# Expert items of 88 slots, and transposes placed singly between 512-column products

## The diff under test

The slots of an item go from 128 to 88 (`SL`), which is set against a mean of 66 tokens per expert. So the stationary operands of the products have 88 columns, their outputs 88 partitions, and the copies and splits of the turned blocks take 4 x 88 instead of 512 elements per partition (`blocks`). Gathers and scatters move 88 rows. The limits from which the passes are counted go from 128 and 256 to 88 and 176.

The four transposes of a group's activated products no longer stand in a row after the gate's second chunk: one follows each three products of that chunk. The eight of the gathered rows no longer stand in a row after the up projection's second chunk: two stand within each three products of that chunk, one before and one after the third. What these transposes wait for is waited for at the start of the chunk.

```diff
+SL = 88
...
-            link(v.tensor_scalar(cnt[:, 8:9], cnt[:, 0:1], 128.5, 1.0, ALU.is_gt, ALU.add))
-            link(v.scalar_tensor_tensor(cnt[:, 9:10], cnt[:, 0:1], 256.5, cnt[:, 8:9], ALU.is_gt, ALU.add))
+            link(v.tensor_scalar(cnt[:, 8:9], cnt[:, 0:1], SL + 0.5, 1.0, ALU.is_gt, ALU.add))
+            link(v.scalar_tensor_tensor(cnt[:, 9:10], cnt[:, 0:1], 2 * SL + 0.5, cnt[:, 8:9], ALU.is_gt, ALU.add))
...
+        def blocks(tile):
+
+            return tile.rearrange("p (k s) -> p k s", s=128)[:, :, 0:SL]
...
-                nc.scalar.activation(actT_h, PS[:, 4, :], ACT.Copy).then_inc(aTh_done, 1)
+                nc.scalar.activation(blocks(actT_h), blocks(PS[:, 4, :]), ACT.Copy).then_inc(aTh_done, 1)
...
-                v.tensor_tensor(actT_l, PS[:, 4, :], actT_h.bitcast(F32), ALU.subtract).then_inc(aTl_done, 1)
+                v.tensor_tensor(blocks(actT_l), blocks(PS[:, 4, :]), blocks(actT_h.bitcast(F32)), ALU.subtract).then_inc(aTl_done, 1)
...
-            def turn_operands(it):
+            def turn_block(k):
+                return nc.tensor.transpose(PS[:, 4, 128 * k:128 * k + SL], aam[:, 128 * k:128 * k + 128],
+                                           con[0:SL, C_ID:C_ID + SL])
+
+            def operand_block(h, k):
+                return nc.tensor.transpose(PS[:, 5 + h, 128 * k:128 * k + SL],
+                                           gx[:, 512 * h + 128 * k:512 * h + 128 * k + 128],
+                                           con[0:SL, C_ID:C_ID + SL])
...
-            def up(c, s, bank, turns, done=None):
+            def up(c, s, bank, turns, done=None, turned=None, fetched=None):
 
                 ready(c + s, turns)
+                if turned is not None:
+                    pe.wait_ge(aa_done, turned + 1)
+                if fetched is not None:
+                    pe.wait_ge(gx_in, 16 * fetched)
                 for k in range(4):
...
-                    ins = mm(PS[:, bank, :], gh[:, 128 * kk:128 * kk + 128], wh, start=kk == 0, stop=False)
+                    ins = mm(PS[0:SL, bank, :], gh[:, 128 * kk:128 * kk + SL], wh, start=kk == 0, stop=False)
                     if k == 0:
                         ins.then_inc(chunk_begun, 1)
-                    mm(PS[:, bank, :], gh[:, 128 * kk:128 * kk + 128], wl, start=False, stop=False)
-                    ins = mm(PS[:, bank, :], gl[:, 128 * kk:128 * kk + 128], wh, start=False, stop=kk == 7)
+                    mm(PS[0:SL, bank, :], gh[:, 128 * kk:128 * kk + SL], wl, start=False, stop=False)
+                    if fetched is not None:
+                        operand_block(k // 2, 2 * (k % 2))
+                    ins = mm(PS[0:SL, bank, :], gl[:, 128 * kk:128 * kk + SL], wh, start=False, stop=kk == 7)
+                    if turned is not None:
+                        back = turn_block(k)
+                        if k == 3:
+                            back.then_inc(aT_ready, 1)
+                    if fetched is not None:
+                        half = operand_block(k // 2, 2 * (k % 2) + 1)
+                        if k % 2:
+                            half.then_inc(gT_ready, 1)
...
                 up(c, 0, 2, g)
-                up(c, 1, 2, g, g_ready)
-                turn(m - 1)
+                up(c, 1, 2, g, g_ready, turned=m - 1)
...
-                up(c + 2, 1, 3, g, u_rdy)
+                up(c + 2, 1, 3, g, u_rdy, fetched=None if new else fetch)
                 if second and not rows:
                     turn_sel(it)
-                if fetch is not None and not new:
-                    turn_operands(fetch)
```

More of the change, by code:

```diff
@@ L211, in program @@
         m1, m2 = con[0:24, C_M1:C_M1 + 1], con[0:24, C_M2:C_M2 + 1]
-        iota = con[0:TT, C_IOTA:C_IOTA + 128]
+        iota = con[0:TT, C_IOTA:C_IOTA + SL]
         iota8 = con[0:TT, C_IOTA:C_IOTA + 8]
@@ L215, in program @@
         row1 = con[0:TT, C_ROW:C_ROW + 3]
-        slot1 = con[:, C_SLOT:C_SLOT + 1]
+        slot1 = con[0:SL, C_SLOT:C_SLOT + 1]
         zt = z[:, :].rearrange("p (t c) -> p t c", c=T)
@@ L275, in program @@
         z_skip = (LINE - z_at) % 512 // 4
-        gx = z[:, 3072 + z_skip:3072 + z_skip + D]
+        gx = z[0:SL, 3072 + z_skip:3072 + z_skip + D]
         hsum = scr[0:TT, 960:960 + 3 * D].rearrange("p (t f) -> p t f", t=3)
@@ L281, in program @@
         yrow = nc.dram_tensor("expert_rows", (NROW, D), F32, kind="Internal").ap()
-        ys = z[:, 4096 + z_skip:4096 + z_skip + D]
+        ys = z[0:SL, 4096 + z_skip:4096 + z_skip + D]
         gh, gl = xh[:, 64:64 + D], xl[:, 0:D]
[L284 to L288, removed]
+        yh, yl = xh[0:SL, 64 + D:64 + 2 * D], xl[0:SL, D:2 * D]
+        sel = ph[0:TT, 0:2, :].rearrange("p a t -> p (a t)")[:, 0:3 * SL].rearrange("p (i s) -> p i s", i=3)
+        selT = pl[0:SL, 0, :]
+        sgm, aam = z[0:SL, z_skip:z_skip + 512], z[0:SL, z_skip + 512:z_skip + 1024]
         rt = z[0:TT, 1600:2200]
@@ L295, in program @@
         rg = sb("rg", [TT, 3, 2 + ITEMS])
-        srs = sb("srs", [128, 1])
+        srs = sb("srs", [SL, 1])
         passes = sb("passes", [1, 2], I32)
-        gidx = sb("gidx", [128, 1], U32)
-        sidx = sb("sidx", [128, 1], U32)
-        gone = sb("gone", [128, 1])
+        gidx = sb("gidx", [SL, 1], U32)
+        sidx = sb("sidx", [SL, 1], U32)
+        gone = sb("gone", [SL, 1])
         idx = nc.alloc_sbuf_tensor_at("idx", [TT, 3, 8], U32, offset=z_at + 1904 * 4)
@@ L865, in gathered @@
                 act.wait_ge(gath_ready, 1)
-                nc.scalar.activation(gx[:, 0:512], PS[:, 5, :], ACT.Copy).then_inc(gx_left, 1)
+                nc.scalar.activation(gx[:, 0:512], PS[0:SL, 5, :], ACT.Copy).then_inc(gx_left, 1)
             def turned(it):
@@ L871, in turned @@
                     act.wait_ge(gT_ready, it * 2 + i + 1)
-                    nc.scalar.activation(gh[:, 512 * i:512 * i + 512], PS[:, 5 + i, :], ACT.Copy).then_inc(gh_done, 1)
+                    nc.scalar.activation(blocks(gh[:, 512 * i:512 * i + 512]), blocks(PS[:, 5 + i, :]), ACT.Copy).then_inc(gh_done, 1)
             def gate(m):
                 act.wait_ge(g_ready, m + 1)
-                nc.scalar.activation(sgm, PS[:, 2, :], ACT.Silu, scale=srs[:, 0:1]).then_inc(sg_done, 1)
+                nc.scalar.activation(sgm, PS[0:SL, 2, :], ACT.Silu, scale=srs[:, 0:1]).then_inc(sg_done, 1)
             def hi(m):
                 act.wait_ge(aT_ready, m + 1)
-                nc.scalar.activation(actT_h, PS[:, 4, :], ACT.Copy).then_inc(aTh_done, 1)
+                nc.scalar.activation(blocks(actT_h), blocks(PS[:, 4, :]), ACT.Copy).then_inc(aTh_done, 1)
             def hi_half(m, i):
@@ L885, in hi_half @@
                 cols = slice(256 * i, 256 * i + 256)
-                nc.scalar.activation(actT_h[:, cols], PS[:, 4, cols], ACT.Copy).then_inc(aTh_done, 1)
+                nc.scalar.activation(blocks(actT_h[:, cols]), blocks(PS[:, 4, cols]), ACT.Copy).then_inc(aTh_done, 1)
             def row_outputs(it):
@@ L892, in row_outputs @@
                 for i in range(2):
-                    nc.scalar.activation(ys[:, 512 * i:512 * i + 512], PS[:, i, :], ACT.Copy,
-                                         scale=sgate[:, 0:1]).then_inc(ys_done, 1)
+                    nc.scalar.activation(ys[:, 512 * i:512 * i + 512], PS[0:SL, i, :], ACT.Copy,
+                                         scale=sgate[0:SL, 0:1]).then_inc(ys_done, 1)
             def group(g, m, back=None, fetch=None, tail=False):
@@ L952, in moe_act @@
                 act.wait_ge(*((y_ready, last + 1) if i else (y_left, 1)))
-                nc.scalar.activation(yh[:, 512 * i:512 * i + 512], PS[:, i, :], ACT.Copy,
-                                     scale=sgate[:, 0:1]).then_inc(yh_done, 1)
+                nc.scalar.activation(yh[:, 512 * i:512 * i + 512], PS[0:SL, i, :], ACT.Copy,
+                                     scale=sgate[0:SL, 0:1]).then_inc(yh_done, 1)
             cast(b + 5 + AHEAD, last * 7 + 6)
@@ L1324, in moe_dve @@
             for ps in range(1, 3):
-                v.tensor_scalar(posm[:, :, NE * ps:NE * ps + NE], posm[:, :, 0:NE], -128.0 * ps, None,
+                v.tensor_scalar(posm[:, :, NE * ps:NE * ps + NE], posm[:, :, 0:NE], -float(SL * ps), None,
                                 ALU.add).then_inc(dve_chain, 1)
-            v.tensor_scalar(posm[:, :, ITEMS:ITEMS + 1], posm[:, :, 0:1], -384.0, None, ALU.add).then_inc(dve_chain, 1)
+            v.tensor_scalar(posm[:, :, ITEMS:ITEMS + 1], posm[:, :, 0:1], -3.0 * SL, None, ALU.add).then_inc(dve_chain, 1)
             n_chain[0] += 5
@@ L1332, in gathered @@
                 dve.wait_ge(gath_ready, 2)
-                v.tensor_copy(gx[:, 512:1024], PS[:, 6, :]).then_inc(gx_right, 1)
+                v.tensor_copy(gx[:, 512:1024], PS[0:SL, 6, :]).then_inc(gx_right, 1)
             gathered()
@@ L1353, in turned @@
                     dve.wait_ge(gh_done, it * 2 + i + 1)
-                    v.tensor_tensor(gl[:, 512 * i:512 * i + 512], PS[:, 5 + i, :],
```

(59 more changed lines are left out.)

## What the kernel has to compute

```python
D_MODEL = 1024
N_EXPERTS = 8
TOP_K = 2
D_EXPERT = 3584

def swiglu(h, w_gu, w_down):
    g, u = jnp.split(h @ w_gu, 2, axis=-1)
    return (jax.nn.silu(g) * u) @ w_down

def moe(h, w_router, w_gu, w_down):
    logits = (h @ w_router).astype(jnp.float32)
    top_v, top_i = lax.top_k(logits, TOP_K)
    top_w = jax.nn.softmax(top_v, axis=-1)
    gates = jnp.sum(jax.nn.one_hot(top_i, N_EXPERTS, dtype=jnp.float32) * top_w[..., None], axis=-2)
    ...
    for e in range(N_EXPERTS):
        out = out + gates[:, e:e + 1] * swiglu(h, w_gu[e], w_down[e])
    return out
```

## Baseline

| | |
|---|---|
| median of 3 runs | 1702.9 us (1702.88 to 1704.03) |
| the profiled execution | 1704.22 us, its span 1702.3 us |
| granted TensorE clock | 0.997 of full |
| TensorE products busy | 1687.8 us, 99% of the span |
| VectorE busy | 1385.3 us, 81% |
| ScalarE busy | 1083.9 us, 64% |
| 1200 to 1300 us, inside the expert stage | TensorE 100.00, VectorE 90.21, ScalarE 74.75 us busy; DMA share 1.01, 379 GB/s |

### Its profile

The page is one execution under the profiler, slowest core; times in us unless marked ns, Lnnn a source line. Parts: engine busy times, 40 slices in busy tenths (PEclk is TensorE's granted clock), DMA queues, the critical chain, the costliest instruction groups (busy, mean ns, idle before and its releaser), DMA issues.

```text
span 1702.3 us, 27212 instructions
## 1 busy us (share of the span) xinstructions
PE 1687.8 (99%) x10326; PEld 1512.7 (89%) x10326; DVE 1385.3 (81%) x1255; ACT 1083.9 (64%) x922; POOL 176.1 (10%) x158
## 2 busy tenths in 40 slices
PE   9999999999999999999999999999999999999997
PEld 8999999999999999888888888888888888888887
DVE  7975766566688767798898989898988888989897
ACT  5345544334553455677777777777777777777766
POOL 1201500000121114320000000000000000000002
PEclk9999999999999999999999999999999999999999
DMA  9654555655565545599999999999999999999990
GB/s 367 221 187 167 174 171 155 219 169 176 175 223 175 186 166 169 194 361 403 370 394 386 364 394 365 370 402 361 390 379 355 393 390 354 394 383 351 400 352 27
DMA packets 281019, 494.91 MB, mean 291 GB/s; under 512 B 8240, under 2 KB 127280, under 8 KB 280944
## 3 DMA queue, kind: packets, MB, share of 16 engines
q1 hardware_dynamic: 274848, 473.03, 76.5%
q0 software_dynamic: 5936, 20.64, 3.9%
q10 hardware_dynamic: 160, 0.17, 0.0%
HBM read 481.58 MB, written 12.23 MB: 290 GB/s over the span
## 4 chain that ended last, share of the span: by engine, by line
PE 94%; DVE 3%; ACT 1%; DMA 1%; issue 0%; POOL 0%; DVEq 0%; SPq 0%; ACTq 0%; POOLq 0%
PE PS L2124 12%; PE PS L2127 12%; PE PS L2128 12%; PE PS L1907 12%; PE PS L1911 11%; PE PS L1910 11%; PE PS L1927 6%; PE PS L1931 6%; PE PS L1930 6%; PE PS L1945 1%; DVE wlo L1519 1%; DMA raw<-in_w_exp_gu 1%; PE PS L2347 1%; ACT whi L982 1%; PE PS L2233 0%; PE PS L1896 0%
## 5 line engine op out<-in xcount | busy, mean ns | idle before, releaser
L1519 DVE TENSOR_TENSOR wlo<-raw,whi 128x2048 fp32r<-128x2048 f32 x448 | 1037.1, 2319 | 217.2 <-ACT whi L982 212.3
L982 ACT ACTIVATE whi<-raw 128x2048 fp32r<-128x2048 f32 x448 | 858.3, 1918 | 360.5 <-PE PS L2124 160.4
L1907 PE MATMUL PS<-whi,xh 128*128 128x512 f32 x896 | 354.8, 396 | 1.7 <-DVE wlo L1519 1.2
L1911 PE MATMUL PS<-whi,xl 128*128 128x512 f32 x896 | 349.6, 390 | 0.0
L1910 PE MATMUL PS<-wlo,xh 128*128 128x512 f32 x896 | 349.0, 389 | 0.0
L2124 PE MATMUL PS<-xh,whi 128*128 128x264 f32 x1168 | 334.6, 286 | 0.0
L2127 PE MATMUL PS<-xl,whi 128*128 128x264 f32 x1168 | 331.7, 284 | 0.0
L2128 PE MATMUL PS<-xh,wlo 128*128 128x264 f32 x1168 | 331.4, 284 | 0.0
L2124 PEld LDWEIGHTS PS<-xh,whi 128*128 128x128 f32 x1168 | 220.7, 189 | 0.7 <-DVE z L1552 0.2
L2127 PEld LDWEIGHTS PS<-xl,whi 128*128 128x128 f32 x1168 | 220.9, 189 | 0.2
L2128 PEld LDWEIGHTS PS<-xh,wlo 128*128 128x128 f32 x1168 | 219.8, 188 | 0.0
(11 more groups left out here) (301 smaller groups left out, 1628.1 us busy)
## 6 DMA issues: line engine op xcount, KB each, us to landing
raw<-in_w_exp_gu SPq DMA_DIRECT2D x224, 1024.0 KB, 6.8
raw<-in_w_exp_down SPq DMA_DIRECT2D x112, 1024.0 KB, 6.2
raw<-in_w_in SPq DMA_DIRECT2D x42, 1024.0 KB, 5.0
raw<-in_w_dense_gu SPq DMA_DIRECT2D x28, 1024.0 KB, 4.9
raw<-in_w_dense_down SPq DMA_DIRECT2D x16, 896.0 KB, 4.8
raw<-in_w_o SPq DMA_DIRECT2D x8, 1024.0 KB, 4.8
raw<-in_w_ple_gate SPq DMA_DIRECT2D x8, 1024.0 KB, 5.5
scr<-in_state_tiles POOLq DMA_DIRECT2D x8, 512.0 KB, 4.1
```

The costliest lines, as they stand in the source:

```text
L982: nc.scalar.activation(whi[:, c % CAST, :], raw[:, c % RAW, :], ACT.Copy).then_inc(hi_done, 1)
L1519: v.tensor_tensor(wlo[:, c % CAST, :], raw[:, c % RAW, :], whi[:, c % CAST, :].bitcast(F32), ALU.subtract).then_inc(lo_done, 1)
L1907: ins = mm(PS[:, bank, :], gh[:, 128 * kk:128 * kk + 128], wh, start=kk == 0, stop=False)
L1911: ins = mm(PS[:, bank, :], gl[:, 128 * kk:128 * kk + 128], wh, start=False, stop=kk == 7)
```

## Expected

TensorE was taken to bound the expert stage, with vector, scalar and DMA work just keeping up. From 1702.9 us, 10 us less at the transposes gave 1693; the forecast was 1694 us, range 1685 to 1705.

## Measured

New time over old: 1.0035, so close to no change.

| | before | changed |
|---|---|---|
| median | 1704.0 us (1702.9 to 1705.7) | 1709.0 us (1705.9 to 1713.0) |
| ratio | | 1.0035, 95% interval 1.0026 to 1.0044 |
| profiled execution | 1704.22 us, span 1702.3 us | 1711.73 us, span 1709.8 us |

The change makes the kernel 0.35% slower, 5.0 us by the medians. The profiled execution is one of the slower ones and is 7.5 us longer. The number of passes stays at one: both traces have 896 products of each gate and up kind.

What follows compares the result with a forecast made beforehand.

Steps and rivals of the forecast that it cites:

- 10 us less at 288 transposes: Expert stage: the bare load after each transpose shrinks with its columns from 0.11 to 0.075 us, 0.035 us each.
- the 4032 products keep their time: Expert stage on TensorE: 512 moving columns set a product's pace, the shorter weight load stays hidden, so no change.
- a transpose's 0.11 us: Rows of four transposes in the expert stage: each costs 0.11 us, read as a weight load laid bare.
- 0.12 us between products in a dense stage: Dense stage: products with fresh weights start 0.12 us apart, taken as support for a bare load of that size.
- one bare load either way: Transposes placed singly: their own load hides, the next product's is bare, so one bare load per transpose as before.
- a break in the stream of products: Single transposes in the expert stage: each of 288 breaks costs 0.15 us, giving 1714 us; slower overall had chance 0.17.
- The pass count: Expert stage: an expert drawing more than 88 tokens would double the passes, adding some 900 us; held unlikely.

## Looking back

### Why the prediction was wrong

The forecast was 1694 us, from 10 us less at 288 transposes, by shorter bare weight loads, and nothing else. Measured were 1709.0 against 1704.0 us, 5 us slower.

**The main cause: products with 88 stationary columns run slower than those with 128.** The prediction said that the 4032 products keep their time, since 512 moving columns set their pace and the shorter load is hidden. This step failed. The load did become shorter, 155 instead of 188 ns. The Trainium skill ("TensorE: Matmul & The Clock Gate", LDWEIGHTS) gives the load time as proportional to the columns, P / 1.2 ns, and the 33 ns that went for 40 columns agree; the durations shown are some 80 ns longer than its figure. But from start to start a product now takes about 233 ns in most stretches and 226.7 only in some, which in the profiled executions adds 12.1 us to the stage (what the products take beyond 226.7 ns each, where nothing stands between them). With the transposes in rows and of 128 columns again, and the products still reading 88, this slower pace cost 13.7 us, against 2.7 in the kernel before, and the kernel took 1713.6 us against 1703.8. With everything else at 88 but the products reading 128 columns again, and the transposes in rows, the pace was back (2.4 us) and the kernel took 1695.3 us. It is not a matter of one odd width: at 96 columns a product takes 230.0 ns throughout. Why a shorter stationary operand slows the stream was not found, nor whether it is the load or the outputs, which shrink to 88 partitions with it; the granted clock is 1.00 at either pace, so it is not the clock.

**The gain at the transposes was sized well, and its reason is half of the true one.** The prediction put a transpose's 0.11 us down to a bare weight load. Within a row this is wrong. In a row of transposes at 88 slots each starts 75 ns after the last instead of 108, although the stationary operand that it loads still has 128 columns: the 88 moving columns shorten it, 33 ns for 40 columns, or 0.83 ns a column. Behind the last transpose of a row both count. From the product before a row of four to the second after it are 0.90 us with transposes and products of 128 columns, 0.81 with the transposes alone at 88, 0.90 with the products alone at 88, and 0.77 with both: the last step shrinks only when the next product's load does too, as the prediction had it, and the transpose as well, which it had not. Placed singly, every transpose is such a last one, and its cost went from 0.12 us at 128 slots to 0.08 at 88; with single transposes no run shortened one of the two alone. In the profiled executions what transposes and the small products of tables add to the stage fell by 8.8 us, against the 10 forecast for the transposes, although it holds part of the products at half clock that are told of below.

The prediction had also taken 0.12 us between products in a dense stage for a bare load. Those products have 264 moving columns; at the rate of the 512-column ones (226.7 ns) that makes 117 ns, an estimate, so that row shows no load. The small products of a table do show one: with 26 moving columns they start 112 ns apart when the stationary operand has 128 columns, and 78 when it has 88.

**Placing the transposes singly gives nothing and costs a little.** The prediction counted it as neutral, one bare load either way. At 128 slots it cost 9.8 us (1713.6 against 1703.8 us); with 88 slots, 3.4 us by the medians (1709.0 against 1705.6 with rows), though the spread there is as large. Most of the cost is not at the transposes themselves, and it has two parts.

The first part is a wait that moved. With single placement a chunk waits at its start for what its transposes will read. Once, near the start of the stage, that is not ready, and TensorE stands still for 2.0 us; right behind this the granted clock is at half for 3 us, 721 to 724 us. By the 80th product the stage was 2.3 us behind the kernel before at 88 slots and 2.7 at 128. In the runs with the transposes in rows neither the wait nor the fall is there.

The second part is a delay of the gate. The transposes now stand ahead of the last products of the gate's chunk, so the gate is ready later; ScalarE, which takes its work in order, waits for it (43.9 us instead of 28.4 in the stage) and rounds the next chunks later; VectorE's low part follows; and the first down product of a group finds its low part just missing. That makes 4.1 us more in gaps (distances over 18 ns too long with nothing between the products) at 128 slots, but only about 1 us in the changed kernel. Moving a plain row of four ahead of the last three products of that chunk, at 128 slots, made such gaps too, 10.3 us of them instead of 1.2, and 1713.2 us. The prediction had looked at what the transposes wait for and not at what waits for the product behind them.

**The other side.** The prediction named a break in the stream of products that costs more each time, 0.15 us, as the way to a slower kernel, at 1714 us. A break cost 0.08 us in the changed kernel; it was the products between the breaks that became slower. The pass count did not double.

### What to carry to other kernels

Where TensorE is the bound and thousands of products stand back to back, compare the distance between starts to the nanosecond before and after a change of operand shape: cutting a stationary operand from 128 to 88 or 96 columns cost 3 to 7 ns on a 512-column product here, and over 4032 products that used up, at 96 columns, and outweighed, at 88, what the shorter transposes gave back. Cut the operand of the short instruction and leave the long one full where the unused columns do no harm: that was the only variant here that was faster, 0.5%. Before putting work in front of a product, look at what waits for that product, not only at what the work itself waits for; and place a wait right before the instruction that needs it, not ahead of the chunk.

### What the runs showed of the hardware that was not expected

- A stream of 512-column products with 88 stationary columns has two paces, 226.7 ns and about 233 (often 229 and 238 in turn), and mostly keeps one until something else interrupts it, for 48 products and more. With 96 columns it is 230.0 ns; with 128 it is 226.7, reached about ten products after an interruption.
- Executions scatter more with 88 columns: with items of 88 slots and rows, 1699.0 to 1709.6 us, where the kernel before stays within 1702.5 to 1704.7 on the same chip. That it is the share of the two paces that differs is likely but not shown, since one execution of each kernel has a trace.
- In a row of transposes of 32-bit data one with 128 moving columns takes 108 ns, with 88 columns 75, though each loads a stationary operand of 128 columns.
- Behind a transpose the next product waits for the longer of two things, the transpose's moving columns and its own load: of 88 and 128 columns, either way round, the step was as long as with 128 and 128, and 34 ns shorter only with 88 and 88.
